# Row gathers of 64 tokens x 2 slots, with v weights of 128 x 64 in two column tiles

### What does this kernel compute?

```python
def peer(h, norm_g, w_q, sub_keys, u, v):          # T = 256 tokens, D = 1024
    xn = rmsnorm(h, norm_g).reshape(T, D)
    q = (xn @ w_q).reshape(T, 8, 256)              # 8 heads
    s1, s2 = scores of both halves of q against 128 sub-keys each
    v1, i1 = top_k(s1, 16); v2, i2 = top_k(s2, 16)
    cs, ci = top_k(all 256 sums v1 + v2, 16)
    experts = e1 * 128 + e2                        # (T, 8 heads x 16 slots)
    gates = softmax(cs)                            # per head
    # for each token t and each of its 128 slots e:
    z   = dot(xn[t], u[experts[t, e]])             # u, v: 16384 rows of 1024 per layer
    act = gelu(z) * gates[t, e]
    out[t] += act * v[experts[t, e]]
    return out                                     # h = h + out
```

### What does the change do?

Each gather now brings rows for 64 tokens and two slots of each: partitions 0 to 63 hold the even slot and partitions 64 to 127 the odd slot of the same 64 tokens. Gathers of the first and of the second 64 tokens alternate. To that end VectorE writes indices and gates in four pieces each (64 partitions to 64 partitions, also across the halves), and ScalarE writes the normed token rows twice, to both halves, into `xrep`. The weights of a gather are a 128 x 64 matrix (two diagonals one above the other), and its product goes to 64 partitions of `acc`; matmuls into the two column halves alternate. VectorE adds no v rows any more, TensorE does them all. The copies of the scaled token rows that VectorE wrote into PSUM and back into `xp` are gone. In the last phase the pieces of routing stand at every second round in place of every round. The number and the size of the gathers stay as they were.

The diff, cut to its core:

```diff
-LAST_ROWS = 5
-VECTOR_ROUNDS, VECTOR_ROWS = (*range(12, 16), *range(28, 32), *range(44, 48)), 2
+PACK = 2
+TOK = P // PACK
...
-    3: ["R", "R", "R", "R", "R", "R"],
+    3: ["R", "", "R", "", "R", "", "R", "", "R", "", "R", ""],
...
-        xp = sb("xp", [P, TILES, D])
+        xp = sb("xp", [P, D])
+        xrep = sb("xrep", [P, PACK, D])
...
+        stack = sb("stack", [P, TOK])
...
-        idx_all = sb("idx_all", [P, PHASES * SLOTS], U32)
-        gate_all = sb("gate_all", [P, PHASES * SLOTS])
+        idx_all = sb("idx_all", [P, 2 * SLOTS], U32)
+        gate_all = sb("gate_all", [P, 2 * SLOTS])
...
-        diag = sb("diag", [P, RING, P])
+        diag = sb("diag", [P, RING, TOK])
...
-                elif n - 1 in VECTOR_ROUNDS and r < VECTOR_ROWS:
-
-                    pool.wait_ge(row_added, by_vector(n - 1) + r + 1)
                 else:
-                    pool.wait_ge(v_used, slot + 2 - by_vector(n))
+                    pool.wait_ge(v_used, slot + 2)
                 nc.gpsimd.indirect_dma_start(
                     out=ring[:, r, :], out_offset=None, in_=table,
-                    in_offset=bass.IndirectOffsetOnAxis(ap=idx_all[:, slot:slot + 1], axis=0)).then_inc(arrived[r], 16)
+                    in_offset=bass.IndirectOffsetOnAxis(ap=idx_all[:, slot % (2 * SLOTS):slot % (2 * SLOTS) + 1], axis=0))\
+                    .then_inc(arrived[r], 16)
 
             for n in range(PHASES * ROUNDS):
                 if n % GROUPS == 0:
-                    pool.wait_ge(idx_ready, n // GROUPS + 1)
+                    pool.wait_ge(idx_ready, PACK * PACK * (n // GROUPS + 1))
...
+                    link(V.tensor_reduce(stack[:, :], ident[:, :].rearrange("p (c m) -> p m c", c=PACK), AX.X, ALU.add))
+                    dve.sem_inc(stack_ready, 1)
...
-                V.tensor_scalar(idx_all[:, phase * SLOTS + lo * TOPK:phase * SLOTS + (lo + heads) * TOPK],
-                                en[:, 0:heads, :].rearrange("p n k -> p (n k)"), float(layer * N_EXPERTS), None, ALU.add)\
-                    .then_inc(idx_ready, heads)
+                for c in range(PACK):
+                    for n in range(PACK):
+                        V.tensor_scalar(turned(idx_all, phase, p)[half(n), :, :, c], by_slot(en, heads)[half(c), :, :, n],
+                                        float(layer * N_EXPERTS), None, ALU.add).then_inc(idx_ready, heads)
...
-                link(V.scalar_tensor_tensor(out=g3, in0=g3, scalar=0.5, in1=over(gsum[:, 0:heads], TOPK), op0=ALU.mult,
-                                            op1=ALU.mult))
+                for c in range(PACK):
+                    for n in range(PACK):
+                        (link if c * PACK + n == PACK * PACK - 1 else tick)(
+                            V.scalar_tensor_tensor(out=turned(gate_all, phase, p)[half(n), :, :, c],
+                                                   in0=by_slot(gate, heads)[half(c), :, :, n], scalar=0.5,
+                                                   in1=over(gsum[half(c), 0:heads], TOPK // PACK), op0=ALU.mult, op1=ALU.mult))
...
-                dve.wait_ge(transposed, count.normed)
-                for c in range(2):
-                    s = slice(c * 512, (c + 1) * 512)
-                    (link if c else tick)(V.tensor_scalar(scp[:, s], xp[:, t, s], xr[:, t:t + 1], None, ALU.mult))
-                if phase + 1 < PHASES:
-                    link(V.tensor_scalar(xp[:, t, :], xp[:, t, :], xr[:, t:t + 1], None, ALU.mult))
...
-                    tokens = scp[:, :] if phase + 1 == PHASES or lo + n < PSUM_ROUNDS else xp[:, t, :]
                     for r in range(RING):
 
+                        if lo + n == 0 and r < PACK:
+                            dve.wait_ge(tokens_ready, PACK * (PACK * phase + r + 1))
                         dve.wait_ge(u_in[r], at(16, 16 * (first + n + 1)))
-                        V.scalar_tensor_tensor(out=u_ring[:, r, :], in0=u_ring[:, r, :], scalar=1.0, in1=tokens,
+                        V.scalar_tensor_tensor(out=u_ring[:, r, :], in0=u_ring[:, r, :], scalar=1.0, in1=xrep[:, r % PACK, :],
                                                op0=ALU.mult, op1=ALU.mult,
...
-                    for r in range(first_for_pe(first + n)):
-
-                        at_row = by_vector(first + n) + r
-                        dve.wait_ge(act_ready, first + n + 1)
-                        dve.wait_ge(v_in[r], 16 * (first + n + 1))
-                        if at_row:
-                            dve.wait_ge(row_added, at_row)
-                        V.scalar_tensor_tensor(out=h[:, t, :], in0=v_ring[:, r, :], scalar=act_w[:, g * RING + r:g * RING + r + 1],
-                                               in1=h[:, t, :], op0=ALU.mult, op1=ALU.add).then_inc(row_added, 1)
...
-                    r0 = RING - LAST_ROWS
-                    last = v_ring[:, r0, :]
-                    weight = lambda r: act_w[:, TOPK - RING + r:TOPK - RING + r + 1]
-                    dve.wait_ge(act_ready, PHASES * ROUNDS)
-                    dve.wait_ge(v_in[r0], 16 * PHASES * ROUNDS)
-                    link(V.tensor_scalar(last, last, weight(r0), None, ALU.mult))
-                    for r in range(r0 + 1, RING):
-                        dve.wait_ge(v_in[r], 16 * PHASES * ROUNDS)
-                        link(V.scalar_tensor_tensor(out=last, in0=v_ring[:, r, :], scalar=weight(r), in1=last,
-                                                    op0=ALU.mult, op1=ALU.add))
                     dve.wait_ge(acc_done, phase + 1)
                     for c in range(2):
                         s = slice(c * 512, (c + 1) * 512)
-                        link(tt(h[:, t, s], acc[:, s], last[:, s], ALU.add))
+                        link(V.tensor_copy(h[:, t, s], acc[:, s]))
...
                 head(1)
-                yield
-                route_part(phase, 0)
+                if phase == 0:
+                    tokens(phase)
...
+            def tokens(phase):
+
+                t = PHASE_OF[phase][1]
+                act.wait_ge(factor_ready, phase + 1)
+                for c in range(PACK):
+                    for n in range(PACK):
+                        A.activation(xrep[half(n), c, :], xp[half(c), :], ACT.Copy, scale=xr[half(c), t:t + 1])\
+                            .then_inc(tokens_ready, 1)
...
+                        act.wait_ge(u_used, RING + SLOTS * phase)
+                        tokens(phase)
...
-                    for r in range(first_for_pe(first + n), rows_for_pe(phase, lo + n)):
-
-                        act.wait_ge(v_used, at(RING, (first + n) * RING + r + 2 - by_vector(first + n)))
-                        A.activation(diag[:, r, :], ident[:, :], ACT.Copy,
+                    for r in range(RING):
+
+                        act.wait_ge(v_used, at(RING, (first + n) * RING + r + 2))
+                        A.activation(diag[:, r, :], stack[:, :], ACT.Copy,
                                      scale=act_w[:, g * RING + r:g * RING + r + 1]).then_inc(diag_ready, 1)
...
-                h_last = any(phase * ROUNDS <= n < (phase + 1) * ROUNDS for n in VECTOR_ROUNDS)
-
                 def round_of(i, n):
                     at = lambda per, value: value if i is None else i * (GROUPS * per) + value
-                    count_of = rows_for_pe(phase, lo + n)
-                    for r in range(first_for_pe(first + n), count_of):
-                        pe.wait_ge(diag_ready, at(RING, worked_by_pe(first + n, r)))
-                        pe.wait_ge(v_in[r], at(16, 16 * (first + n + 1)))
+                    last = hi == ROUNDS and n == hi - lo - 1
+                    for q in range(0, RING, PACK):
                         for s in halves:
-                            ins = M(acc[:, s], diag[:, r, :], v_ring[:, r, s], start=h_last and lo + n == 0 and r == 0,
-                                    stop=not h_last and hi == ROUNDS and n == hi - lo - 1 and r == count_of - 1)
-                        ins.then_inc(v_used, 1)
+                            for r in range(q, q + PACK):
+                                if s is halves[0]:
+                                    pe.wait_ge(diag_ready, at(RING, (first + n) * RING + r + 1))
+                                    pe.wait_ge(v_in[r], at(16, 16 * (first + n + 1)))
+                                ins = M(acc[half(r % PACK), s], diag[:, r, :], v_ring[:, r, s], start=False,
+                                        stop=last and q + PACK == RING)
+                                if s is halves[1]:
+                                    ins.then_inc(v_used, 1)
...
-                    for s in halves if not h_last else ():
+                    for s in halves:
```

More of the change, by code:

```diff
@@ L55 @@
 ROW_LINKS = 4
-PSUM_ROUNDS = 6
 PIECES = (((0, 512, 2, 0), (512, 256, 1, 512), (768, 256, 1, 0)), ((0, 512, 1, 0), (512, 512, 1, 512)))
@@ L231, in build @@
         en = sb("en", [P, PART, TOPK])
+        gate = sb("gate", [P, PART, TOPK])
         gsum = sb("gsum", [P, PART])
@@ L271, in build @@
```

(55 more changed lines are left out.)

### Where does the old version spend its time?

One profiled execution on the slowest core, in us unless ns is written; L12 is line 12 of the kernel. 1 busy time (PEld: TensorE's weight loads), 2 busy tenths in 40 slices (PEclk: granted clock), 3 DMA queues, 4 the chain that ended last, 5 costly groups with the idle time before them and its releaser, 6 DMA issues.

```text
span 1631.2 us, 16346 instructions
## 1 busy us (share of the span) xinstructions
PE 1383.4 (85%) x5036; PEld 811.8 (50%) x5036; DVE 1145.5 (70%) x2871; ACT 275.6 (17%) x762; POOL 1044.2 (64%) x1030
## 2 busy tenths in 40 slices
PE   7998889989987789978888788898888887777776
PEld 7887455556564345634345444554436533333332
DVE  2658979676686886865577788586668788845555
ACT  1221112221111111121111101212211111111110
POOL 0005777777665666677775666577777677777774
PEclk9999999989999899989899899999999998899998
DMA  9778999999999999999999999999999999999998
GB/s 348 310 298 324 409 411 410 413 411 411 412 411 412 408 408 412 412 409 398 409 410 413 410 377 412 413 412 404 407 408 411 358 410 409 409 408 410 410 410 332
DMA packets 164241, 647.10 MB, mean 397 GB/s; under 512 B 18624, under 2 KB 18880, under 8 KB 151616
## 3 DMA queue, kind: packets, MB, share of 16 engines
q0 software_dynamic: 147456, 536.94, 83.0%
q1 hardware_dynamic: 16704, 109.17, 16.5%
HBM read 644.99 MB, written 1.05 MB: 396 GB/s over the span
## 4 chain that ended last, share of the span: by engine, by line
PE 46%; DMA 20%; DVE 13%; POOL 12%; issue 6%; ACT 3%; DVEq 0%; ACTq 0%; POOLq 0%
PE acc L1456 27%; DMA u_ring<-in_u,idx_all 14%; POOL u_ring L431 8%; DMA v_ring<-in_v,idx_all 6%; PE bank L1231 6%; PE bank L1235 6%; DVE u_ring L860 5%; POOL v_ring L431 4%; PE bank L1211 2%; PE bank L1409 1%; DVE arena L453 1%; ACT diag L1130 1%; DVE xn L453 1%; ACT arena L955 1%; ACT xT L940 1%
## 5 line engine op out<-in xcount | busy, mean ns | idle before, releaser
L1456 PE MATMUL acc<-v_ring,diag 128*128 128x512 f32 x1932 | 921.0, 637 | 194.0 <-ACT diag L1130 174.7
L1456 PEld LDWEIGHTS acc<-v_ring,diag 128*128 128x128 f32 x1932 | 389.7, 205 | 703.2 <-issue 547.0
L431 POOL DMA_INDIRECT u_ring<-in_u,idx_all x512 | 519.2, 1014 | 292.7 <-issue 148.2
L431 POOL DMA_INDIRECT v_ring<-in_v,idx_all x512 | 522.9, 1021 | 277.3 <-PE acc L1456 167.0
L860 DVE SCALAR_TENSOR_TENSOR u_ring<-u_ring,scp 128x1024 f32<-128x1024 f32 x272 | 324.8, 1219 | 125.1 <-DMA u_ring<-in_u,idx_all 117.1
L860 DVE SCALAR_TENSOR_TENSOR u_ring<-u_ring,xp 128x1024 f32<-128x1024 f32 x240 | 289.9, 1225 | 124.0 <-DMA u_ring<-in_u,idx_all 116.8
L1130 ACT ACTIVATE diag<-ident,act_w 128x128 f32<-128x128 f32 x483 | 148.1, 388 | 15.7 <-DVE act_w L874 15.7
L1235 PE MATMUL bank<-w_ring,xT 128*128 128x256 f32 x576 | 127.2, 380 | 4.9 <-ACTq L941 4.9
L1235 PEld LDWEIGHTS bank<-w_ring,xT 128*128 128x128 f32 x576 | 108.6, 190 | 21.9 <-ACTq L941 5.8
L1231 PEld LDWEIGHTS bank<-xT,w_ring 128*128 128x128 f32 x896 | 103.7, 196 | 5.1 <-issue 3.4
L1231 PE MATMUL bank<-xT,w_ring 128*128 128x128 f32 x896 | 104.0, 279 | 1.3 <-ACTq L941 1.3
(11 more groups left out here) (161 smaller groups left out, 936.8 us busy)
## 6 DMA issues: line engine op xcount, KB each, us to landing
w_ring<-in_wall SPq DMA_DIRECT2D x86, 1024.0 KB, 8.6
u_ring<-in_u,idx_all POOLq DMA_INDIRECT x512, 12.0
v_ring<-in_v,idx_all POOLq DMA_INDIRECT x512, 12.1
u_ring<-in_wall SPq DMA_DIRECT2D x4, 1024.0 KB, 9.8
v_ring<-in_wall SPq DMA_DIRECT2D x3, 1024.0 KB, 10.4
arena<-in_wall SPq DMA_DIRECT2D x3, 1024.0 KB, 16.7
gains<-in_gains SPq DMA_DIRECT2D x5, 512.0 KB, 13.4
kept<-in_wall SPq DMA_DIRECT2D x2, 1024.0 KB, 13.5
```

The source lines that it names most:

```text
L431: nc.gpsimd.indirect_dma_start(out=ring[:, r, :], out_offset=None, in_=table, in_offset=bass.IndirectOffsetOnAxis(ap=idx_all[:, slot:slot ...
L1456: ins = M(acc[:, s], diag[:, r, :], v_ring[:, r, s], start=h_last and lo + n == 0 and r == 0, stop=not h_last and hi == ROUNDS and n == hi ...
```

### How long did it take before?

| what | value |
|---|---|
| time, median of 3 (lowest to highest) | 1634.3 us (1634.09 to 1634.42) |
| profiled execution, its own time | 1633.35 us |
| its span in the profile | 1631.2 us |
| TensorE busy (matmuls) | 1383.4 us, 85% of the span |
| VectorE busy | 1145.5 us, 70% |
| ScalarE busy | 275.6 us, 17% |
| GpSimd busy (issuing the gathers) | 1044.2 us, 64% |
| bytes moved by DMA | 647.10 MB, mean 397 GB/s |
| queue of the gathers (q0) | 536.94 MB, 83.0% of the 16 DMA engines' time |
| queue of the weights (q1) | 109.17 MB, 16.5% |
| chain that ended last, by engine | TensorE 46%, DMA 20%, VectorE 13%, GpSimd 12% |

### Faster or slower?

Change in run time: +0.64%.

The changed kernel is slower: 1644.2 us (1642.07 to 1647.87, 8 runs) against 1634.2 us before (1633.33 to 1634.73, 8 runs). The ratio is 1.0064, with a 95% interval of 1.0053 to 1.0075. The span of the profiled execution went from 1631.2 to 1643.2 us.

What follows compares the result with a forecast made beforehand. The prediction took the kernel as bound by DMA from the start of the gathers to the end. Its terms, 1.2 + 4 - 1 + 1, gave about 5 us faster, so 1629 us, range 1620 to 1641.

Steps and rivals of the forecast that it cites:

- The step that failed: Whole kernel from the first gathers: DMA-bound, same bytes and gathers, so gains only before the gathers, in dips and tail.
- Ahead of the gathers: 120 to 140 us: VectorE's two token-row scalings leave the routing, about 1.5 us, less three small index writes; 1.2 us won.
- In the dips: Short DMA dips: VectorE loses 24 v rows, some 31 us, and TensorE's v matmuls fall; 4 us back from all dips.
- The dip that was read as VectorE's load: 1288 to 1294 us: DMA at 254 GB/s, about 2.3 us lost, with VectorE busy for 5.57 of 6 us.
- Between phases: ScalarE writes token rows, about 4 x 1.06 us a phase, mostly covered by gathers already queued; 1 us charged.
- In the tail: End of kernel: VectorE's five-row chain leaves; TensorE's 32 instructions, 16 in a row side by side, near 8 us; 1 us won.
- The forecast's own rival: Column tiles do not overlap, tail's 32 instructions near 15 us, TensorE loaded in full rounds: about 1641 us; slower by over 0.2%: 0.20.

### Why was the prediction wrong?

The forecast was 5 us faster, 1629 us, and the kernel became 10 us slower.

**The main cause.** The changed kernel gives VectorE's product of u rows and token rows both inputs from SBUF, where the kernel before read the token rows from PSUM in the first six rounds of each phase and in the whole last phase. While VectorE runs such products without a pause, GpSimd takes 1.99 us to issue a gather that otherwise takes 0.94 us, and DMA runs dry behind it: 361 GB/s where it was 394 in the first 120 us of gathers. Moving this one input to SBUF in the kernel before took that from 1634.1 to 1647.9 us; moving it back to PSUM in the changed kernel took this from 1644.2 to 1636.05 us, 8.2 of the 10 us. The Trainium skill, page "SBUF — State Buffer", section "Who interferes with whom", says that a VectorE instruction with two SBUF inputs contends with a GpSimd instruction that reads SBUF, and that one with at most one SBUF input, outside VectorE's two-port modes, does not. The traces agree: the gather reads its indices from SBUF, and its issue takes 1.99 us beside the product with two SBUF inputs and 0.94 us beside the one with a single SBUF input. That it is the reading of the indices that is held was not tested by itself.

**The step that failed.** The prediction said that the kernel is bound by DMA from the start of the gathers, that the change moves the same bytes in the same number of gathers, and that it can therefore "win only where DMA is not full". The bytes were right, but a full DMA queue was taken as given. It is kept full by GpSimd, at 0.94 + 0.30 = 1.24 us a gather, and DMA takes 0.524 MB / 410 GB/s = 1.28 us for one. The margin, where DMA carries nothing but gathers, is 0.04 us. By that estimate one held issue (1.05 us more) is won back only over 1.05 / 0.04, some 26 gathers. Near the start of the gathers 14 of 84 issues were held, and DMA fell from 394 to 361 GB/s there; in the last phase, between 1440 and 1560 us, 6 of 91 were, and it fell from 409 to 397 GB/s. Where weights pass too and GpSimd waits for buffers anyway, held issues did not show in what DMA moved: 411 GB/s before and after between 250 and 530 us. So the step had the cost of GpSimd's issues at nothing, and it is not. The diff line that moved the product's second input from `scp` to `xrep` was read as a removed copy, not as a changed memory.

**Ahead of the gathers** 1.2 us were to be won, by the scalings of the token rows that leave VectorE. Nothing was: the first index write began at 129.87 us before,

```profile
129.87 0.17 DVE L779 TENSOR_SCALAR idx_all<-en 128x16 uint32<-128x16 f32 x1
...
130.33 1.08 POOL L431 DMA_INDIRECT u_ring<-in_u,idx_all  x1 [127.75 <-DVE idx_all L779]
```

and at 129.89 us after, followed by three more:

```profile
129.89 0.76 DVE L780 TENSOR_SCALAR idx_all<-en 64x8 uint32<-64x8 f32 x4
...
130.94 1.08 POOL L428 DMA_INDIRECT u_ring<-in_u,idx_all  x1 [128.36 <-DVE idx_all L780]
```

So the scalings, 2.2 us of VectorE that ended at 119.95 us, had not been what the routing waited for. They stood in a wait for ScalarE's scores: the top-k began at 120.99 us before and at 121.01 us after, with 1.04 and 3.31 us of idle time ahead of it,

```profile
120.99 0.49 DVE L739 MAX8 tv<-arena 128x8 f32<-128x128 f32 x2 [1.04 <-ACTq L1086]
...
121.01 0.49 DVE L739 MAX8 tv<-arena 128x8 f32<-128x128 f32 x2 [3.31 <-ACTq L1065]
```

the first line from the kernel before, the second from the changed one. And the four pieces (0.76 us) put the first gather off by 0.6 us.

**In the dips** 4 us were to come back as VectorE gave up its v rows. The dip that was read as VectorE's load (254 GB/s at 1288 to 1294 us) shows on GpSimd's own timeline of the kernel before what it was:

```profile
1287.17 1.99 POOL L431 DMA_INDIRECT u_ring<-in_u,idx_all  x1 [0.30 <-issue]
1289.46 1.99 POOL L431 DMA_INDIRECT u_ring<-in_u,idx_all  x1 [0.30 <-issue]
1291.76 1.99 POOL L431 DMA_INDIRECT u_ring<-in_u,idx_all  x1 [0.30 <-issue]
```

Three issues of 1.99 us in a row, in a round that already read its token rows from SBUF: it reads as the same hold, in small. GpSimd had also waited 4.07 us for one of VectorE's v rows some 14 us earlier. But with those rows gone, in the changed kernel with its token rows back in PSUM for the early rounds, GpSimd waited 6.70 us for TensorE at that place, the late rounds still read SBUF, three issues of 1.98 to 1.99 us stood at 1285 to 1292 us, and the same window still ran at 273 GB/s. Over 1270 to 1330 us DMA moved 375 GB/s before, 366 GB/s in that kernel and 367 GB/s in the changed one: this dip gave nothing back.

**Between phases** 1 us was charged for ScalarE's token rows. The kernel with its tokens back in PSUM shows VectorE waiting 4.37 and 1.11 us for them ahead of the last phase. What that costs in the end was not measured by itself.

**In the tail** 1 us was to be won, by 32 matmuls, 16 in a row on two tiles, in near 8 us. This term was mis-sized: at the pitch that the prediction quoted for it, 12 matmuls in 7.05 us, 16 in a row are 9.4 us, and they took 9.30 us. From the start of the last matmuls to the end of the span went 13.5 us where it had been 12.9. In both kernels the first of these matmuls ran mostly at the 1.2 GHz level, at a mean granted clock of 0.55 before and 0.57 after, and the later ones at the 2.4 GHz level (windows: us, TensorE, its weight loads, VectorE, ScalarE, GpSimd, PEclk, DMA share, GB/s; two of the kernel before, then two of the changed one):

```profile
1618.30:1622.00 3.70, 3.69 (x5) 1.70 (x6) 0.89 (x2) 0.54 (x2) 0.00 (x0) 0.55 0.96 382
1622.00:1625.40 3.40, 3.36 (x8) 1.14 (x6) 3.33 (x3) 0.00 (x0) 0.00 (x0) 1.00 0.12 51
...
1629.70:1634.00 4.30, 4.29 (x12) 2.52 (x14) 0.00 (x0) 1.63 (x7) 0.44 (x1) 0.57 1.00 398
1634.00:1639.00 5.00, 5.00 (x22) 2.05 (x18) 0.00 (x0) 0.00 (x0) 0.00 (x0) 1.00 0.09 32
```

That the tiles run side by side was right: at a clock of 1.00 a matmul takes 5.00 / 22 = 0.23 us where it took 3.36 / 8 = 0.42 us, and one at a time, at the pitch of the kernel before (12 in 7.05 us, 0.59 us each), 32 would take near 19 us.

**The forecast's own rival**, tiles that do not overlap and about 1641 us, named the right side and, by 3 us, nearly the right time, for a reason that the trace refutes: that was luck. Its near 15 us for the tail's matmuls is also less than the 19 us that the quoted pitch gives.

### What carries over to other kernels?

When a kernel is bound by DMA, ask what keeps the queue full and by what margin: where GpSimd issues a gather in 1.24 us, DMA serves it in 1.28 us and carries nothing else, anything that holds GpSimd is as dear as a slower DMA. Before moving an operand of VectorE from PSUM to SBUF, look at how long GpSimd's instructions take beside rows of either kind; both kinds stood in the trace of the kernel before. And where VectorE is busy in a dip, look at the duration of the other engines' single instructions there before its load is taken for the cause.

### What did the runs show of the hardware that was not expected?

VectorE's row product takes 1.22 us whether its second input is in PSUM or in SBUF: it does not show the conflict, and GpSimd's issue beside it shows all of it, 0.94 against 1.99 us. How long an issue is held goes by the moment at which it starts. In the changed kernel a product starts at 144.04 us, and the issue that starts 0.04 us into it takes 1.99 us; an issue at 290.58 us, 0.35 us into a product, takes 1.68 us; one at 1621.51 us, 1.04 us into the product of 1620.47 us, takes 0.99 us. So an issue reads as held until the product that is running ends.

This explains why the pace of the products matters. An issue and the pause behind it, 1.24 us, are longer than the 1.145 us from one product to the next where these follow without a pause, so the next issue again starts just inside a product and waits it out: the issues at 144.08 and 146.38 us stand 2.30 us apart, two products. Where each product waits for its row from DMA, products start some 1.28 us apart, and the issues from 1620 to 1628 us, which start near a product's end, took 0.96 to 0.99 us.

Two 128 x 64 column tiles in float32 took a third off TensorE's time for an instruction on the v rows, at a lower mean clock (0.842 where it was 0.942): 641.6 us / 2048 = 313 ns, where it was 921.0 / 1932 = 477 ns. At an equal clock of 1.00, at the end of the program, it came near to half, 0.23 us where it was 0.42 us.
